# Expert output matrices issued by ScalarE on a queue of its own in a one-core decoder layer

### Which function is being tuned?

```python
def hierarchical_moe(h, w_coarse, b_coarse, w_fine, b_fine, w_exp_in, w_exp_out):
    ...
    top_logit, local = lax.top_k(fine_sel, EXPERT_TOPK)
    w = jax.nn.softmax(top_logit, axis=-1) * p_top
    expert_id = grp * EXPERTS_PER_GROUP + local
    combine = jnp.sum(jax.nn.one_hot(expert_id, N_EXPERTS, dtype=jnp.float32) * w[..., None], axis=1)
    y = jnp.zeros(t.shape, jnp.float32)
    for e in range(N_EXPERTS):
        gate, up = jnp.split(t @ w_exp_in[e], 2, axis=-1)
        y = y + combine[:, e:e + 1] * ((jax.nn.silu(gate) * up) @ w_exp_out[e]).astype(jnp.float32)
```

### What was edited?

The output thirds from number 33 on, all but the very last, are skipped in SyncE's loop. ScalarE issues them itself: after its copy of expert n's right columns, which waits until TensorE has finished that expert's output matmuls, it issues every such output third whose slot was held by a third up to the output third of expert n. It reads the expert's number from `expert_at`, as SyncE does.

```diff
+        BY_ACT = [third for third in range(3 * SLOTS, E * EXP - 1) if USES[third][1] == 2]
...
                         load_half(third, expert[n], 0, landed_half[third - SLOTS])
+                    if third in BY_ACT:
+                        continue
                     n_used, part_used = USES[third - SLOTS]
...
+                def load_outputs(n):
+
+                    for third in BY_ACT:
+                        if THIRD.get((n - 1, 2), -1) < third - SLOTS <= THIRD[n, 2]:
+                            o = USES[third][0]
+                            e = act.value_load(expert_at[ORDER[o]:ORDER[o] + 1, 0:1], min_val=0, max_val=E - 1)
+                            act.dma_start(third_rows(third), w_exp_out[0][bass.ds(e, 1), :, :]
+                                          .rearrange("a (p k) n -> p (a k) n", p=P)).then_inc(third_sem(third)[0], 16)
+
+                act.wait_ge(s_order, 1)
                 n = highs = 0
...
                         right_columns(n, width, at_slot)
+                        load_outputs(n)
                         n += 1
```

### Where does the old version spend its time?

One profiled execution on the slowest core, in us unless ns is written; L12 is line 12 of the kernel. 1 busy time (PEld: TensorE's weight loads), 2 busy tenths in 40 slices (PEclk: granted clock), 3 DMA queues, 4 the chain that ended last, 5 costly groups with the idle time before them and its releaser, 6 DMA issues.

```text
span 772.0 us, 10276 instructions
## 1 busy us (share of the span) xinstructions
PE 731.4 (95%) x4195; PEld 425.2 (55%) x4195; DVE 236.9 (31%) x567; ACT 127.5 (17%) x249; POOL 20.0 (3%) x39
## 2 busy tenths in 40 slices
PE   7999999999999999999999999998998799879994
PEld 6859944488888884544445345344343434342442
DVE  3446399653305013562112112112211111110211
ACT  3424011116214010211101101011010001100110
POOL 1112000110000000000000000000000000000000
PEclk9999999999999999999999999999999799989998
DMA  9972244363333683699999999999999999999994
GB/s 321 387 271 74 97 146 180 110 206 130 110 110 110 277 376 110 224 371 432 427 428 427 425 431 424 430 425 428 427 426 426 429 428 426 430 425 429 427 427 180
DMA packets 38240, 246.30 MB, mean 319 GB/s; under 512 B 4483, under 2 KB 6704, under 8 KB 25522
## 3 DMA queue, kind: packets, MB, share of 16 engines
q1 hardware_dynamic: 35506, 244.94, 78.0%
q10 hardware_dynamic: 2688, 0.69, 0.4%
HBM read 244.58 MB, written 1.05 MB: 318 GB/s over the span
## 4 chain that ended last, share of the span: by engine, by line
PE 73%; DMA 24%; DVE 1%; ACT 0%; issue 0%; SPq 0%; ACTq 0%; DVEq 0%
PE ps L1422 18%; PE ps L1670 14%; DMA ring<-in_w_exp_in_dram 11%; PE ps L1434 9%; PE ps L1692 6%; DMA ring<-in_w_exp_out_dram 6%; DMA arena<-in_w_exp_in_dram 6%; PE ps L1446 5%; PE ps L1644 4%; PE ps L1740 4%; PE ps L1592 4%; PE ps L1712 2%; PE ps L1465 2%; PE ps L1730 1%; PE ps L1682 1%; DMA xs_hT<-in_x_dram 1%
## 5 line engine op out<-in xcount | busy, mean ns | idle before, releaser
L1422 PE MATMUL ps<-xs_hT,ring 128*128 128x256 f32 x640 | 140.8, 380 | 0.2 <-DVE xs_hT L864 0.2
L1422 PEld LDWEIGHTS ps<-xs_hT,ring 128*128 128x128 f32 x640 | 120.9, 190 | 17.4 <-issue 1.6
L1670 PE MATMUL ps<-ring,arena 128*64 128x512 f32 x320 | 75.3, 615 | 4.6 <-DMA ring<-in_w_exp_in_dram 2.6
L1434 PE MATMUL ps<-ring,xs_hT 128*128 128x512 f32 x160 | 69.2, 592 | 0.0
L1670 PE MATMUL ps<-arena 128*64 128x512 f32 x256 | 60.5, 615 | 1.0 <-DMA arena<-in_w_exp_in_dram 0.9
L1289 DVE TENSOR_TENSOR arena<-arena,ps 128x256 f32<-128x256 f32 x20 | 12.1, 606 | 137.5 <-ACT arena L772 137.5
L1434 PEld LDWEIGHTS ps<-ring,xs_hT 128*128 128x128 f32 x160 | 30.3, 190 | 36.9 <-issue 36.8
L1644 PE MATMUL ps<-causal,arena 128*128 128x128 f32 x416 | 49.7, 278 | 0.0
L1670 PEld LDWEIGHTS ps<-ring,arena 128*64 128x64 f32 x320 | 21.8, 135 | 50.7 <-issue 42.7
L1644 PEld LDWEIGHTS ps<-causal,arena 128*128 128x128 f32 x416 | 48.0, 194 | 3.0 <-issue 3.0
L1740 PE MATMUL ps<-level_mask,chunk_keep 128*128 128x512 f32 (+1 forms) x104 | 48.1, 605 | 1.0 <-DVE level_mask L1308 1.0
(11 more groups left out here) (261 smaller groups left out, 608.8 us busy)
## 6 DMA issues: line engine op xcount, KB each, us to landing
ring<-in_w_exp_in_dram SPq DMA_DIRECT2D x34, 2048.0 KB, 39.5
arena<-in_w_exp_in_dram SPq DMA_DIRECT2D x25, 2048.0 KB, 39.7
ring<-in_w_exp_out_dram SPq DMA_DIRECT2D x18, 2048.0 KB, 40.2
ring<-in_w_in_dram SPq DMA_DIRECT2D x14, 2048.0 KB, 10.0
arena<-in_w_exp_out_dram SPq DMA_DIRECT2D x8, 2048.0 KB, 40.1
xs_hT<-in_w_exp_in_dram SPq DMA_DIRECT2D x4, 2048.0 KB, 37.7
xs_hT<-in_w_exp_out_dram SPq DMA_DIRECT2D x3, 2048.0 KB, 48.2
ring<-in_w_out_dram SPq DMA_DIRECT2D x2, 2048.0 KB, 8.1
```

The costliest lines, as they stand in the source:

```text
L1422: last = mm(o[:, c * S2:(c + 1) * S2], w[:, k, c * P:(c + 1) * P], hT[:, k, :], start=k == 0, stop=k == KD - 1)
L1434: last = mm(o[:, a * W:(a + 1) * W], hT[:, k, a * P:(a + 1) * P], w[:, k, :], start=k == 0, stop=k == KD - 1)
L1670: last = mm(ps[f * CAP:(f + 1) * CAP, 6 + n % 2, :].rearrange("p (g q b) -> p g q b", g=2, b=2), xg[:, k, at_slot:at_slot + CAP], high_col ...
```

### How fast was the old version?

| quantity | value |
|---|---|
| time, median of 3 runs | 773.09 us (772.68 to 775.61) |
| profiled execution: its time, its span | 774.14 us, 772.0 us |
| TensorE (PE) busy | 731.4 us, 95% |
| VectorE (DVE), ScalarE (ACT) busy | 236.9 us, 127.5 us |
| read from HBM | 244.58 MB |
| share of the chain that ended last | PE 73%, DMA 24% |
| TensorE's waits for landed weights, from 480 us on | L1712 11.7 us, L1730 3.8 us, L1692 5.2 us, L1670 3.5 us |

### What did the forecast say?

The prediction took the saturated transfer engines as the bound: 14.5 us lateness less 2.9 us slack gives 11.6, taken as 9, so 773.1 + 9 = 782 us, range 773 to 788.

### Faster or slower?

Run time went up by 1.5%.

| | before | after |
|---|---|---|
| time, median | 773.14 us (4 runs, 772.68 to 775.61) | 786.76 us (4 runs, 786.49 to 787.28) |
| ratio, with its 95% interval | | 1.0153 (1.0132 to 1.0175) |
| profiled execution: its time, its span | 774.14 us, 772.0 us | 786.49 us, 784.1 us |
| TensorE's waits for landed weights, from 480 us on | 24.2 us | 32.0 us |

The kernel became slower by 1.5% as the ratio estimates it from all executions; the two medians alone, 13.6 us apart, give 1.8%. The profiled execution of before was 1 us slower than its median and that of after 0.3 us faster than its own, so the two traces differ by 12.1 us.

A forecast was written before the change was run, and what follows sets the result against it.

The forecast's parts named there:

- Transfers are the limit, and the change removes no byte: From about 340 us on, 16 saturated transfer engines move 427 GB/s at a share of 1.01; the change removes no byte.
- ScalarE has room for the issues: The change moves 2 to 4 issues per block from SyncE, which does not bind, to ScalarE, mostly idle there.
- An output overtakes, and each costs the inputs behind it one third's time: With two queues sharing the engines, each output landing ahead delays inputs TensorE needs first by 4.85 us.
- An output, nearly alone on its queue, lands in some 10 us: On ScalarE's queue an output lands in some 10 us after issue, not 40, if the queues share the engines.
- Up to three outputs jump ahead, so the input is 14.5 us late: In the last full 64-row block, the second third, used at 698.34, comes about 3 x 4.85 = 14.5 us later.
- A slack of 2.9 us: TensorE's waits for transfers behind that point, 0.23, 0.37 and 2.25 us, are subtracted from the 14.5 us lateness.
- Lower clock after stalls: Stalls may lower TensorE's clock: 16 matmuls took 5.35 us after a 2.42 us wait, against 3.65; no term in the sum.
- the allowance: The reduction from 11.6 to 9 us, as outputs take a while under sharing and the 92nd third's is issued late.
- The other side: Engines serve the second queue no sooner, thirds land in nearly the old order, 773 us; within 0.5% was given 21%.

### Why was the prediction right, and where its sum was off?

**The main cause.** A third below is 2 MB of weights: an expert's output matrix or half of its input matrix. Output matrices near the end, issued on ScalarE's nearly empty queue, take half of the saturated transfer engines, and their bytes land ahead of input matrices that TensorE needs sooner. Before the change TensorE used the overtaken input at 698.3 us and the two outputs that overtook it at 713.7 and 721.2; after it, that input landed 10.3 us later. TensorE cannot make up the lateness, because it works almost without a gap from there to the end (before, it waited for transfers only 0.23, 0.37 and 2.25 us). With the last four outputs alone on ScalarE's queue the kernel took 785.0 us against 774.2, while with the other sixteen alone it took 773.9. The change took 786.8 against 773.1 (ratio 1.0153, 1.0132 to 1.0175).

**Transfers are the limit, and the change removes no byte: held.** Before and after, between 680 and 710 us, 427 GB/s flow at an engine share of 1.01. The Trainium skill ("DMA: Bandwidth & Descriptors", section "Rules for kernel authors") says that spreading transfers over issuing engines brings no bandwidth and saves only time of the issuing sequencer. The trace agrees, with 427 GB/s on one queue and on two, and here the sequencer's time had not been the limit.

**ScalarE has room for the issues: held.** The prediction spoke of 2 to 4 issues per block; one to three outputs of a block are moved. With all its twenty register reads and issues kept, but 64 bytes in each, the kernel took 774.5 us, the same as before (ratio 1.0001, 0.9989 to 1.0013).

**An output overtakes, and each costs the inputs behind it one third's time: held.** The prediction took 4.85 us a third. One output moved alone to ScalarE's queue (number 85 of the thirds) made the input behind it land 4.8 us late, and two moved alone 9.8 us. In the changed kernel the split of the engines between 700 and 710 us was 51.6% for ScalarE's queue and 49.6% for SyncE's.

**An output, nearly alone on its queue, lands in some 10 us: mis-sized.** Outputs landed 14 to 24 us after their issue. The first packets come late, and the second of a pair waits for the first: with output 85 alone on ScalarE's queue, issued at 673.67 us, that queue moved nothing before 677.1.

**Up to three outputs jump ahead, so the input is 14.5 us late: mis-sized.** In the change two did: from the issue of the first until that input had landed, ScalarE's queue moved 4.29 MB, 2.0 thirds. The third output was issued at 697.8 and landed at 720.3, after the input. The input's matmuls started 10.35 us later than before. Two thirds are 9.7 us of it, and the remaining 0.6 is about what the whole stream of bytes was late in this execution (its last piece landed at 763.0 against 762.5), which is an estimate. More than two can jump: with the last four outputs alone on ScalarE's queue 2.6 thirds did, and the input landed 12.3 us late.

**A slack of 2.9 us, the sum of TensorE's later waits for transfers, takes up lateness: mis-sized.** It was 1.7. The last wait of 2.25 us for the last third can't be used up whole: once the bytes are early, the same matmuls still wait 1.15 us for VectorE's product. So 0.23 + 0.37 + (2.25 - 1.15) = 1.7, and with one output moved a lateness of 4.83 us came out as 3.0 at the last output matmuls.

**Lower clock after stalls: named, and given no number in the sum.** The matmuls after the 4.10 us wait took 6.35 us in place of 3.82, 2.5 us more, with a granted clock of 0.50 from 708.7 to 711.0 us (1.2 of 2.4 GHz) where it had been 1.00 before the change. A wait of 0.97 us for the second half of the next expert's input, which before had none, came on top.

The sum by measured terms: 10.35 + 2.53 + 0.97 - 1.7 = 12.15 us, against a shift of the last output matmuls of 12.10, from 761.42 to 773.52. The prediction had 14.5 - 2.9 = 11.6 in that place and took it down to 9 for outputs that come late. Its lateness was 4.2 us too high and its slack 1.2 us too high; the allowance took 2.6 off, and 3.5 us of slow matmuls and of the next wait stood in no term. That these partly cancel is luck, and the total was still too low: 782 us predicted, 786.8 measured, inside the range of 773 to 788. Of the 13.6 us between the medians, 1.5 are no term of this sum: the two profiled executions are 12.1 us apart.

**The other side, that the second queue is served no sooner, so that thirds land in the old order and the time stays at 773 us:** it did not occur. Landing medians of 19 us for outputs on ScalarE's queue and 38 us for inputs on SyncE's in the changed kernel show it.

**What did not matter: the sixteen earlier outputs.** They overtake as well and make TensorE late in the middle, but with them alone the inputs of the last two blocks, no longer overtaken, landed before TensorE was there, it fell behind by only 3.5 us in the block where the change fell behind by 12.9, the last third was again waited for (1.43 us), and the time was unchanged (ratio 0.9996, 0.9983 to 1.0008). Here lateness counted only where TensorE had no waits left ahead of it to take it up.

### What carries over to other kernels?

When the transfer engines are saturated, the order in which pieces land is a resource, and a second queue gives it away: here the two queues had half of the engines each (51.6% and 49.6%) while one held two or three transfers and the other seven, so the short queue's pieces landed first. Keep a stream whose consumer is in order on one queue, and judge a move of transfers by what waits behind them, not by the issuing engine's time. Judge it in the last stretch above all: 16 of 20 moved transfers cost nothing by themselves, 4 near the end cost 10.8 us.

### What did the runs show of the hardware that was not expected?

- Between a transfer's issue on an empty second queue and its first bytes 3.4 to 3.6 us pass while the other queue keeps the engines full. In the run with output 85 alone, issued at 673.67 us, ScalarE's queue moved nothing until 677.1. At the end of the changed kernel, where the engines were idle, ScalarE's store issued at 778.29 moved its first bytes 0.9 us later. The shares of the first run's stretch from 672 to 678 us:

```profile
q1 hardware_dynamic: 154, 2.26, 88.5%
q10 hardware_dynamic: 16, 0.26, 10.8%
```

- A stall of 4 us cost TensorE more than the stall. The windows view of the changed kernel, with the granted clock as the third number from the right:

```profile
708.70:711.00 2.30, 2.30 (x6) 0.74 (x8) 0.00 (x0) 0.00 (x0) 0.00 (x0) 0.50 0.99 420
711.00:715.00 4.00, 4.00 (x13) 0.95 (x9) 0.00 (x0) 0.00 (x0) 0.00 (x0) 0.61 1.01 430
715.00:725.00 10.00, 9.03 (x36) 3.32 (x36) 1.87 (x9) 1.15 (x3) 0.00 (x0) 1.00 1.00 426
```

The clock stood at 0.50 after TensorE had been idle for 4.10 us and was back at 1.00 by 715 us. In the run with the issues held back the same happened after a wait of 5.39 us (6.56 us for 16 matmuls), and in the changed kernel after one of 2.13 us (5.43 us, from 699.15 on), which cost nothing, as TensorE then waited for the next input anyway. After the 1.41 us wait of the run with one output it did not (3.82 us), nor after the 3.23 us wait at 690.72 of the run with the sixteen early outputs (1.93 us for 32 matmuls, as elsewhere). So the length of a wait alone doesn't tell what it costs; what does, these runs don't show.
